# Router logits from x itself: scale folded into the router's columns, root and shift added afterwards

## The edit

The router's product no longer reads hT. With a the feature's factor (norm weight times 1 + scale), r the token's root and b the shift, h = x * a * r + b, so h @ W = r * (x @ (a * W)) + b @ W. VectorE writes a * W for both streams (`wr_amp`, in a buffer for gathered tokens that is unused then), before the gated residual. TensorE multiplies it with xT right behind the feature sums: sixteen products of 128 columns, for sixteen of 256 before. Eight more products of 2 columns give b @ W. VectorE multiplies the result with rstd (`lgT`) after the first two rootings, and adds the router's bias to b @ W (`lgb`). TensorE turns lgT and adds lgb in the same bank. In layer 0 `modulation(4)` now comes after the router's products. The token transposes wait for hT themselves.

```diff
+        lgb = sb("lgb", [NG + NE, NS])
+        wr_amp = hg[:, 2, 1:4, :].rearrange("p k t -> p (k t)")[:, 0:KT * NS * (NG + NE)].rearrange("p (k s n) -> p k s n", k=KT, s=NS)
...
                 feature_sums(l, 1, B[4])
+                pe.wait_ge(*router_scaled.at(l, 1))
+                pe.wait_ge(*xs_ready.at(l, 4))
+                for s in range(NS):
+                    for k in range(KT):
+                        ins = pe.matmul(B[5][0:NG + NE, s * N:s * N + N], wr_amp[:, k, s, :], xT[:, k, s * N:s * N + N],
+                                        start=(k == 0), stop=(k == KT - 1))
+                ins.then_inc(lg_psum.sem, 1)
+                for k in range(KT):
+                    ins = pe.matmul(B[6][0:NG + NE, 256:256 + NS], wr[:, k, :], modB[:, KT + k, :], start=(k == 0), stop=(k == KT - 1))
+                ins.then_inc(shift_psum.sem, 1)
                 pe.wait_ge(*std_ready.at(l, 1))
                 if next_units(l):
                     modulation(4, B[4])
-                pe.wait_ge(*xs_ready.at(l, 4))
-
-                for j in range(4):
-                    pe.wait_ge(*h_ready.at(l, 5 + j))
-                    pe.wait_ge(*hd_ready.at(l, 4 + j + 1))
-                    for k in (2 * j, 2 * j + 1):
-                        ins = pe.matmul(B[5][0:NG + NE, 0:T], wr[:, k, :], hT[:, k, :], start=(k == 0), stop=(k == KT - 1))
+                pe.wait_ge(*lgT_ready.at(l, 2))
+                own = cst[0:NG + NE, C_ID:C_ID + NG + NE]
+                for q in range(NS):
+                    lines = B[6][:, q * (NG + NE):(q + 1) * (NG + NE)]
+                    pe.matmul(lines, lgb[:, q:q + 1].broadcast_to([NG + NE, P]), own, start=True, stop=False)
+                    ins = pe.matmul(lines, lgT[:, q * N:q * N + N], own, start=False, stop=True)
                 ins.then_inc(lg_psum.sem, 1)
                 for s in range(NS):
                     for j in range(2):
+                        pe.wait_ge(*h_ready.at(l, 4 + 2 * j + 2))
+                        pe.wait_ge(*hd_ready.at(l, 4 + 2 * j + 2))
                         for k in range(4 * j, 4 * j + 4):
                             ins = pe.transpose(B[2 * s + j][:, (k % 4) * P:(k % 4) * P + P], hT[:, k, s * N:s * N + N], ident)
                         ins.then_inc(tok_psum.sem, 1)
-                    if s == 0:
-                        pe.wait_ge(*hd_ready.at(l, 9))
-                        for q in range(NS):
-                            ins = pe.transpose(B[6][:, q * (NG + NE):(q + 1) * (NG + NE)], lgT[:, q * N:q * N + N], cst[0:NG + NE, C_ID:C_ID + NG + NE])
-                        ins.then_inc(lg_psum.sem, 1)
...
                 rooted(l, 1, 0)
+                rooted(l, 1, 1)
+                dve.wait_ge(*lg_psum.at(l, 1))
+                dve.tensor_tensor(lgT[:, :], B[5][0:NG + NE, 0:T], rstd[0:NG + NE, :], ALU.mult).then_inc(lgT_ready.sem, 1)
+                dve.wait_ge(*shift_psum.at(l, 1))
+                dve.tensor_tensor(lgb[:, :], B[6][0:NG + NE, 256:256 + NS], rbias[:, 0:1].broadcast_to([NG + NE, NS]), ALU.add).then_inc(lgT_ready.sem, 1)
                 for j in range(4):
-                    if j < 3:
-                        rooted(l, 1, j + 1)
+                    if j < 2:
+                        rooted(l, 1, j + 2)
                     affine(l, 1, j)
...
+                columns = [P, KT, NS, NG + NE]
+                dve.tensor_tensor(wr_amp, wr.unsqueeze(2).broadcast_to(columns), amp[:, 1, :, :].unsqueeze(3).broadcast_to(columns),
+                                  ALU.mult).then_inc(router_scaled.sem, 1)
                 dve.wait_ge(*mod_ready.at(l, 4))
                 gated_residual(l, 0)
 
                 inverse_root(l, 1)
                 second_norm(l)
-                dve.wait_ge(*lg_psum.at(l, 1))
-                dve.tensor_scalar(lgT[:, :], B[5][0:NG + NE, 0:T], rbias[:, 0:1], None, ALU.add).then_inc(hd_ready.sem, 1)
                 dve.wait_ge(*lg_psum.at(l, 2))
```

More of the change, by code:

```diff
@@ L411, in build @@
         h_ready = signal("h_ready", 2 * 4)
-        hd_ready = signal("hd_ready", 4 + 5)
+        hd_ready = signal("hd_ready", 2 * 4)
+        router_scaled = signal("router_scaled")
+        shift_psum = signal("shift_psum")
+        lgT_ready = signal("lgT_ready", 2)
         ada_copied = signal("ada_copied", ADA_GROUPS)
```

## The computation

```python
def modulate(x, norm_w, shift, scale):
    return rms_norm(x, norm_w) * (1 + scale) + shift

x = x + g1 * (mix @ p['w_out'])
h = modulate(x, p['norm2_w'], sh2, sc2)
gp = jax.nn.softmax(h @ p['moe_wg'] + p['moe_bg'], axis=-1)      # 4 groups
gw, gi = lax.top_k(gp, 1)
el = (h @ p['moe_we'] + p['moe_be'])                             # 32 experts, those of group gi are kept
ev, ei = lax.top_k(jax.nn.softmax(el, axis=-1), TOP_K)
x = x + g2 * hier_moe(h, p)                                      # SwiGLU experts, weighted by gi, ei
```

## Baseline

| what | value |
|---|---|
| median of 3 runs | 916.26 us (915.67 to 918.97) |
| the profiled execution's own time | 916.67 us, span 914.9 us |
| TensorE busy | 833.9 us (91%) |
| VectorE, ScalarE, GpSimd busy | 416.7, 327.9, 137.9 us |
| mean DMA rate | 318 GB/s |
| chain that ended last | TensorE 77%, DMA 11%, VectorE 7%, ScalarE 3% |
| layer 0, from feature sums to the first expert's product | 186.02 to 216.12 us |
| layer 1, from the square root to the first expert's product | 636.74 to 663.61 us |
| layer 1, last expert load before that product, first after it | issued at 635.93 and at 665.59 us |

### Its profile

How to read it: one execution, slowest core, us unless ns; L and a number is a source line. 1 busy time by engine, 2 the same in 40 slices (tenths; PEclk the granted TensorE clock), 3 DMA queues, 4 the chain that set the end, 5 groups by cost and what they waited for, 6 DMA issues and landing times.

```text
span 914.9 us, 20453 instructions
## 1 busy us (share of the span) xinstructions
PE 833.9 (91%) x8812; PEld 570.8 (62%) x8812; DVE 416.7 (46%) x889; ACT 327.9 (36%) x722; POOL 137.9 (15%) x140
## 2 busy tenths in 40 slices
PE   4799999997959999999979998998699999999996
PEld 2299656865626666655555985677556666666554
DVE  1349988255303322323264797952543232323225
ACT  2457217142313233322245842442333223323222
POOL 0000100000302231324200002000012222222320
PEclk9799989999979999999998998999799999999998
DMA  9963945949999999999953477364489999999971
GB/s 375 419 223 139 381 184 219 381 171 389 424 417 415 414 412 413 416 412 412 388 225 138 138 276 272 145 271 162 174 347 385 395 416 410 415 416 410 399 278 47
DMA packets 66857, 291.00 MB, mean 318 GB/s; under 512 B 22084, under 2 KB 22564, under 8 KB 40656
## 3 DMA queue, kind: packets, MB, share of 16 engines
q1 hardware_dynamic: 47216, 279.28, 75.7%
q0 software_dynamic: 17728, 9.84, 3.6%
q10 hardware_dynamic: 1824, 0.58, 0.3%
HBM read 376.22 MB, written 1.47 MB: 413 GB/s over the span
## 4 chain that ended last, share of the span: by engine, by line
PE 77%; DMA 11%; DVE 7%; ACT 3%; SPq 1%; issue 1%; ACTq 0%; DVEq 0%
PE bank L1349 16%; PE bank L1021 9%; PE bank L1380 8%; PE bank L1392 7%; PE bank L1258 6%; DMA ring<-in_moe_w 5%; PE bank L1319 5%; PE bank L1360 5%; PE bank L973 4%; DMA later<-in_moe_w 3%; DMA ada<-in_ada 3%; PE bank L1139 2%; PE bank L1041 1%; PE bank L1422 1%; PE bank L1042 1%; PE bank L1162 1%
## 5 line engine op out<-in xcount | busy, mean ns | idle before, releaser
L1891 DVE TENSOR_TENSOR hid<-bank,act 128x64 f32<-128x64 f32 x94 | 21.1, 225 | 253.1 <-ACT act L931 253.1
L923 ACT ACTIVATE part<-bank 128x256 f32<-128x256 f32 x94 | 36.1, 384 | 186.5 <-PE bank L1349 186.3
L1392 PE MATMUL bank<-sT,hT 128*128 128x256 f32 (+1 forms) x384 | 101.8, 392 | 0.0
L1349 PE MATMUL bank<-later,hg 128*32 128x256 f32 x1536 | 94.5, 387 | 7.7 <-DMA later<-in_moe_w 6.2
L1349 PE MATMUL bank<-ring,hg 128*32 128x256 f32 x1472 | 90.3, 386 | 11.0 <-DMA ring<-in_moe_w 7.9
L1883 DVE COPY hT<-bank 32x256 f32<-32x256 f32 x188 | 78.0, 415 | 5.8 <-PE bank L1380 2.5
L1349 PEld LDWEIGHTS bank<-later,hg 128*32 128x32 f32 x1536 | 45.8, 111 | 44.2 <-issue 11.2
L1349 PEld LDWEIGHTS bank<-ring,hg 128*32 128x32 f32 x1472 | 44.3, 111 | 46.5 <-issue 12.2
L916 ACT ACTIVATE hT<-bank 32x256 f32<-32x256 f32 x188 | 70.9, 377 | 6.6 <-PE bank L1380 3.1
L1360 PEld LDWEIGHTS bank<-cst,part 128*128 128x128 f32 x376 | 49.3, 191 | 38.3 <-ACT part L923 25.9
L668 POOL DMA_INDIRECT ring<-in_moe_w,row_up x28 | 28.3, 1010 | 294.4 <-DVE row_down L1828 224.2
(11 more groups left out here) (310 smaller groups left out, 1420.9 us busy)
## 6 DMA issues: line engine op xcount, KB each, us to landing
later<-in_moe_w SPq DMA_DIRECT2D x96, 1024.0 KB, 11.3
ring<-in_moe_w SPq DMA_DIRECT2D x96, 1024.0 KB, 11.4
ring<-in_ada SPq DMA_DIRECT2D x40, 1024.0 KB, 7.8
ring<-in_win SPq DMA_DIRECT2D x14, 1024.0 KB, 9.1
ada<-in_ada SPq DMA_DIRECT2D x8, 1024.0 KB, 15.2
ring<-in_wout SPq DMA_DIRECT2D x8, 1024.0 KB, 7.1
ops<-in_ops POOLq DMA_DIRECT2D x2, 1616.5 KB, 14.0
ring<-in_win_ckv SPq DMA_DIRECT2D x2, 768.0 KB, 8.6
```

What stands on the lines that cost most here:

```text
L923: act.activation(part[:, par, :], B[4][:, 0:256], ACT.Copy).then_inc(part_ready.sem, 1)
L1349: ins = pe.matmul(B[4][CAP * c:CAP * c + CAP, 0:256], hg[:, buf, k + c % 2, c0:c0 + CAP], w[c // 2][:, (k + c % 2) * 256:(k + c % 2) * 256 ...
L1392: ins = pe.matmul(B[r][:, j * T:j * T + T], yS[rows, q % 2, (2 * r + j) * P:(2 * r + j + 1) * P], sT[rows, q % 2, :], start=(q == 0 and j ...
```

## Measured

New time over old: 0.9929, so faster.

The changed kernel takes 909.77 us (907.50 to 910.79, six runs); the kernel before, run beside it, took 915.62 us (913.95 to 918.97, six runs). The ratio is 0.9929 with a 95% interval of 0.9913 to 0.9946: faster by 0.5% to 0.9%. The profiled execution took 909.8 us, its span is 908.0 us.

What follows compares the result with a forecast made beforehand. The prediction saw a chain of single steps between gated residual and routing, with the experts waiting behind it. Gains of 5.4 us (layer 1) and 1.5 us (layer 0) sum to 6.9, so 916.3 - 6.9 = 909.3 us, range 906.5 to 913.0.

Steps and rivals of the forecast that it cites:

- The chain of layer 1: Between gated residual and routing in layer 1: logits at 643.6 us, not 649.0, held by VectorE's queue; about 5.4 us gained.
- half speed through the gathering: Layer 1: TensorE gets half speed through the gathering and first experts, so the layer gives its gain back; 919 us.
- way to slower: Late modulation block in layer 0 and TensorE at half speed in layer 1 bring 919 us; chance of slower 0.05.
- a second modulation block in layer 0 that stalls: Layer 0: the later modulation block delays the last two adaptive-weight loads, so the second block stalls 2 us past today's.
- Layer 0, forecast 1.5 us: Layer 0: logits 3 us earlier, but expert loads start after the second modulation block, behind the token transposes; 1.5 us gained.
- the first modulation block was to move back by about 2 us: Layer 0: router products put ahead of the modulation block, which took 3.66 us from 190.20, move it back about 2 us.

## Afterwards

### Why the prediction was right, and where a term was off

The forecast was 909.3 us (906.5 to 913.0); 909.77 was measured. The main cause is the one forecast: in layer 1 the router's products no longer stand behind the root and the affine steps, and the logits are copied 5.84 us earlier. Made in layer 1 alone the change took 4.9 us off (ratio 0.9946, interval 0.9926 to 0.9966); made in layer 0 alone it took nothing off that can be told from noise (1.0001, 0.9991 to 1.0011). Both together measured 0.9929 (0.9913 to 0.9946).

That the two times lie only 0.5 us apart is in part luck. The forecast added up 6.9 us. The two medians differ by 5.85 us, the ratio's interval stands for 4.9 to 8.0 us, and the traces put 4.72 us down to the change in layer 1 and next to nothing that is sure in layer 0.

**The chain of layer 1, forecast 5.4 us.** The sum took two rootings, two small steps and the end of VectorE's queue as all that is left behind the root, and set the copy of the logits 5.4 us earlier. It came 5.84 us earlier (15.94 us after the first feature sum before, 10.10 after). The forecast had the copy 3.3 us behind the second rooting, the trace has 2.9. That the copy would wait for VectorE's own rootings and affine steps, not for the turning, was right: the turning ends at 641.10, VectorE's last affine steps run from 641.28 on, and the copy follows them at 642.05 without a wait. The scaling of the columns took 0.75 us and lay in a wait of VectorE, of which 6.71 us were left (7.38 before).

**How much of it is clock.** The old products ran at a granted clock of 0.55; TensorE had stood idle for 4.6 us ahead of them. When matmuls of constants kept it busy there in the kernel before, the same products took 3.81 us and not 6.45, and the logits came 2.13 us earlier. The other 3.7 us come from the place: at full clock the old products still ended 1.1 us after ScalarE's last affine step, and the copy came 1.3 us after them; with the new products it comes 1.3 us ahead of that affine step's end.

**What was given back in layer 1.** The sum let all of the gain pass to the end. Of 5.84 us, 4.72 were left at the first expert product, because the 32 gathering matmuls ran at a granted clock of 0.60, not 0.73, and their stretch took 7.45 us, not 6.32. That the clock sets this length is shown: with TensorE kept busy by matmuls of constants between the logits and the gathering the clock of the gathering was 1.00, its stretch took 4.91 us, and the kernel 906.34 us (0.9902, interval 0.9880 to 0.9924). That the change is what made the half clock last longer is not shown: the stretch took 7.29 us with the old router too, when only the clock of the old products had been held up. The prediction had named half speed through the gathering, as part of its way to slower; the gathering began at half clock with both routers, and it cost 1.1 us more after the change. The other part of that way, a second modulation block in layer 0 that stalls, did not come: the block started 0.55 us earlier. The page TensorE: Matmul & The Clock Gate of the Trainium skill says (section "What's actually happening") that a gate passes all or half of the clock's pulses, by how busy the array has been lately. The traces agree: the same matmul follows the one before after 0.12 us at full and 0.21 us at half clock.

**From the first expert product on, nothing is lost.** In layer 1 the rest of the kernel takes 245.3 us in four of six profiled runs, with the old and the new router, and 246.4 in two, one late load apart. So a microsecond won ahead of it is a microsecond of the kernel's time.

**Layer 0, forecast 1.5 us: the term that was mis-sized.** The logits were to come 3 us earlier and the expert loads 1.5 us. They came 1.4 and 0.54 us earlier, and the change in layer 0 alone moved the time by at most 0.8 us. The step that failed is the size of the new products: the first modulation block was to move back by about 2 us for them, and it moved back by 3.5 (from 4.18 to 7.69 us after the first feature sum). The prediction took the old ones as sixteen products, and the description of the change set the new ones beside them as sixteen of half the columns. In the trace each product leaves two records: sixteen records are eight products of 256 columns, and the new ones are sixteen products of 128, as many columns in all. They took 3.61 us, with 0.53 for the shift and 1.0 for the turning, now four products where it was two (0.3 us); the old products took 4.47 us in layer 0, at full clock, waits included. In this stretch TensorE was busy for 13.90 of 14.95 us before, so only 1.05 us of waiting could go, and new work took half of that. The frame was right all the same: the loads hang on the second modulation block, and that block on TensorE's queue.

**What stays open.** Of the 0.64 us won at the first expert product of layer 0, 0.11 were left at the feature sums of layer 1 in the two traces. But the stretch between them, unchanged code, took 255.5 to 259.0 us in the six profiled runs, so one trace of each does not tell what layer 0 adds. A load that came 1.0 us late near the end is in the profiled runs of the two kernels with the old router in both layers and in none of the other four; whether it belongs to the change is open. With layer 1 alone (4.72 us, 0.9948 of the time before) the sum lies just outside the measured interval (0.9913 to 0.9946), and what makes up the rest, layer 0 or the late load, the runs do not tell.

### What to carry to other kernels

A norm in front of a small product is a scale for each token and for each feature. The feature's part can go into the weights ahead of time and the token's part behind the product, which takes the product off the chain behind the norm; here it paid in the layer in which the engine was waiting there (4.9 us), and nothing could be measured where its queue was full already. Count the idle time of the engine in the stretch first, since that is the most a reordering can win where that engine's queue sets the pace; and when counting products, check how many records of the trace one product leaves. After a chain has been shortened, look at the granted clock of what follows: here the gathering began at half clock with both routers, and keeping TensorE busy ahead of it took its stretch from 7.45 to 4.91 us.

### What the runs showed of the hardware

The length of a stage that begins at half clock is not fixed. The same 32 gathering matmuls of layer 0, unchanged code in an unchanged place, took 5.58, 5.60 and 6.69 us from the first start to the copy of the last piece in three runs (the kernel before, the one changed in layer 1 only, the one with fillers, matmuls of constants that nobody reads, in layer 1 only), and 6.36 and 5.59 us in two runs with the new router ahead of them. So of the longer gathering in layer 0 nothing can be put down to the change. In layer 1 it took 5.55 and 5.61 us with the old router and 6.68 and 6.69 with the new one, but 6.53 with the old router when fillers stood ahead of its products; so there, too, the longer time is not the new router's alone. The same shows ahead of all that the change touches: one modulation block of 64 records, around 116 to 122 us, took 4.93 to 6.52 us in the six profiled runs. With fillers right ahead of the gathering (2.4 to 2.8 us of them) it took 4.1 us in both layers, and the kernel with them was the faster one.
